# Softmax probabilities of a sliding-window attention turned by DMA transposes instead of TensorE

## The edit

The four TensorE transposes of a step and their semaphore are gone. SyncE issues one DMA transpose from `PB` to a new SBUF tile `PTR` in the slot where TensorE had turned it, once the exponentials are there and VectorE has read the last contents of `PTR`; VectorE's two mask products read `PTR` instead of PSUM, and ScalarE waits for the DMA's end before it overwrites `PB`.

```diff
+        PTR = sb("ptr", [128, 4, 128], BF16)
...
-        s.sc, s.pt, s.av, s.op = sem("sc"), sem("pt"), sem("av"), sem("op")
+        s.sc, s.av, s.op = sem("sc"), sem("av"), sem("op")
...
+        s.ptd = sem("ptd")
...
-                if 31 <= sl <= 45 and (sl - 31) % 2 == 0:
-                    i = (sl - 31) // 2
-                    if i == 0:
-                        pe.wait_ge(s.cvar, k + 1)
-                    else:
-                        pe.wait_ge(s.pte, 8 * k + i)
-                    pe.wait_ge(s.ex, 8 * k + i + 1)
-                    ptb = bank(6).bitcast(BF16)
-                    for h in range(4):
-                        ins = pe.transpose(ptb[:, h * 128:(h + 1) * 128], PB[:, h, :], IDB[:])
-                    ins.then_inc(s.pt, 1)
...
                     if 8 * k + i > 0:
-                        act.wait_ge(s.pt, 8 * k + i)
+                        act.wait_ge(s.ptd, 16 * (8 * k + i))
                     act.wait_ge(s.nm, 8 * k + i + 1)
...
                     c = 8 * k + i
-                    ptb = bank(6).bitcast(BF16)[:, 0:512].rearrange("p (h q) -> p h q", h=4)
-                    dve.wait_ge(s.pt, c + 1)
+                    dve.wait_ge(s.ptd, 16 * (c + 1))
                     if c > 0:
                         dve.wait_ge(s.av, c)
-                    dve.tensor_tensor(PTC[:], ptb, rep(MCUR[:], 4, 128), ALU.mult)
-                    dve.tensor_tensor(PTP[:], ptb, rep(MPRV[:], 4, 128), ALU.mult).then_inc(s.pte, 1)
+                    dve.tensor_tensor(PTC[:], PTR[:], rep(MCUR[:], 4, 128), ALU.mult)
+                    dve.tensor_tensor(PTP[:], PTR[:], rep(MPRV[:], 4, 128), ALU.mult).then_inc(s.pte, 1)
...
+                if 31 <= sl <= 45 and (sl - 31) % 2 == 0:
+                    c = 8 * k + (sl - 31) // 2
+                    sp.wait_ge(s.ex, c + 1)
+                    if c > 0:
+                        sp.wait_ge(s.pte, c)
+                    sp.dma_start_transpose(PTR[:], PB[:].rearrange("p h j -> p (h j)")).then_inc(s.ptd, 16)
```

## The computation

```python
D_MODEL, BATCH, SEQ, DEPTH, D_FF = 1024, 8, 4096, 2, 2816
HEAD_DIM, N_Q_HEADS, N_KV_HEADS, WINDOW, BLK = 64, 8, 2, 128, 128

def sliding_window_attention_sinks(q, k, v, sinks):
    ...
    kw, vw = banded(k), banded(v)         # previous block + current block
    scores = jnp.einsum("bnqkgd,bnjkd->bnkgqj", qb, kw).astype(jnp.float32) * (1.0 / math.sqrt(d))
    ...
    mask = (rel >= 0)[None] & (rel < WINDOW)[None] & (k_pos >= 0)  # (nblk, BLK, 2BLK)
    scores = jnp.where(mask[None, :, None, None], scores, NEG_BIG)
    sink = sinks.astype(jnp.float32).reshape(1, 1, kvh, grp, 1, 1)
    m = jnp.maximum(jnp.max(scores, axis=-1, keepdims=True), sink)
    p = jnp.exp(scores - m)
    p = p / (jnp.sum(p, axis=-1, keepdims=True) + jnp.exp(sink - m))
    o = jnp.einsum("bnkgqj,bnjkd->bnqkgd", p.astype(v.dtype), vw)
    return o.reshape(bsz, s, h * d)

for l in range(DEPTH):
    x = x + 0.5 * rms_norm(swiglu(rms_norm(x, ffn1_pre_g[l]), ffn1_w_gu[l], ffn1_w_down[l]), ffn1_post_g[l])
    ...
    x = x + rms_norm(y @ w_out[l], mix_post_g[l])
    x = x + 0.5 * rms_norm(swiglu(rms_norm(x, ffn2_pre_g[l]), ffn2_w_gu[l], ffn2_w_down[l]), ffn2_post_g[l])
```

## Where the time went without the edit

| | |
|---|---|
| time, median of 3 runs | 5006.31 us (4992.22 to 5009.87) |
| profiled execution, its own time | 4999.1 us |
| its span, slowest core (6) | 4997.6 us; the cores 4962.8 to 4997.6 us |
| mean granted TensorE clock, core 6 | 0.970 |
| TensorE matmuls busy | 4580.8 us (92%) |
| VectorE busy | 2976.2 us (60%) |
| ScalarE busy | 2057.5 us (41%) |
| DMA queue of SyncE | 65.7% of 16 engines' span |
| chain that ended last | PE 66%, DMA 8%, DVE 8%, issue 7%, ACT 5% |

### One profiled run, no edit

How to read it: one execution, slowest core, us unless ns; L and a number is a source line. 1 busy time by engine, 2 the same in 40 slices (tenths; PEclk the granted TensorE clock), 3 DMA queues, 4 the chain that set the end, 5 groups by cost and what they waited for, 6 DMA issues and landing times.

```text
span 4997.6 us, 75452 instructions; the slowest of 8 cores (4962.8 to 4997.6 us)
## 1 busy us (share of the span) xinstructions
PE 4580.8 (92%) x22019; PEld 2092.1 (42%) x22464; DVE 2976.2 (60%) x4965; ACT 2057.5 (41%) x4305; POOL 506.0 (10%) x989
## 2 busy tenths in 40 slices
PE   4688878999999999999999999999999999999979
PEld 2333333444444444444444444444444444444434
DVE  1227573756657565574756657475665747576663
ACT  3555473544444444444433333333333333333431
POOL 0010101001111100111001111110111110110110
PEclk8898989999999999999999999999999999999989
DMA  7886677777877778787765656555565655555524
GB/s 170 246 271 197 187 226 222 237 237 223 258 228 229 224 232 259 222 256 225 225 208 176 182 162 189 162 159 175 164 184 162 186 165 171 166 162 171 156 89 160
DMA packets 624766, 990.00 MB, mean 198 GB/s; under 512 B 298352, under 2 KB 406896, under 8 KB 624368
## 3 DMA queue, kind: packets, MB, share of 16 engines
q1 hardware_dynamic: 624368, 985.15, 65.7%
HBM read 811.99 MB, written 114.29 MB: 185 GB/s over the span
## 4 chain that ended last, share of the span: by engine, by line
PE 66%; DMA 8%; DVE 8%; issue 7%; ACT 5%; SPq 3%; POOL 1%; DVEq 0%; ACTq 0%; POOLq 0%
PE ps L460 20%; PE ps L472 18%; PE ps L491 11%; PE ps L518 7%; PE ps L665 4%; DMA st<-ffn_w_gu 3%; PE ps L503 3%; DMA st<-ffn_w_down 2%; DVE mf L966 2%; DMA xnt<-xb 1%; DMA st<-w_in 1%; DVE x L944 1%; POOL sm L1187 1%; ACT xnt L762 1%; PE ps L615 1%
## 5 line engine op out<-in xcount | busy, mean ns | idle before, releaser
L460 PE MATMUL ps<-xnt,fw 128*128 128x512 bf16 x5500 | 1369.3, 390 | 257.0 <-DVE t L921 148.0
L472 PE MATMUL ps<-xnt,fw 128*128 128x512 bf16 x5499 | 1335.7, 383 | 8.5 <-issue 1.5
L921 DVE SCALAR_TENSOR_TENSOR t<-t,ps 128x512 f32<-128x512 f32 x704 | 481.9, 684 | 840.3 <-ACT t L694 838.7
L491 PE MATMUL ps<-fw,ht 128*128 128x512 bf16 x3876 | 885.4, 383 | 65.5 <-DVE t L935 59.2
L460 PEld LDWEIGHTS ps<-xnt,fw 128*128 128x128 bf16 x5632 | 546.3, 100 | 927.3 <-issue 337.0
L472 PEld LDWEIGHTS ps<-xnt,fw 128*128 128x128 bf16 x5632 | 557.8, 99 | 689.3 <-issue 43.6
L694 ACT ACTIVATE t<-ps 128x512 f32<-128x512 f32 x704 | 415.4, 594 | 1012.4 <-PE ps L460 995.7
L966 DVE SCALAR_TENSOR_TENSOR mf<-cin,par,mf 128x512 f32<-128x512 bf16 x960 | 661.1, 744 | 0.0
L491 PEld LDWEIGHTS ps<-fw,ht 128*128 128x128 bf16 x3968 | 387.9, 99 | 552.9 <-issue 110.3
L927 DVE TENSOR_TENSOR ht<-t,ps 128x512 bf16<-128x512 f32 x682 | 468.9, 688 | 170.1 <-PE ps L472 134.4
L1183 POOL TENSOR_SCALAR sm<-sm 128x1 f32<-128x1 f32 x256 | 69.3, 271 | 3268.6 <-ACT xnt L762 1893.7
(11 more groups left out here) (151 smaller groups left out, 3431.6 us busy)
## 6 DMA issues: line engine op xcount, KB each, us to landing
fw<-scr_gu SPq DMA_DIRECT2D x648, 512.0 KB, 5.0
fw<-scr_dn SPq DMA_DIRECT2D x290, 512.0 KB, 4.2
st<-ffn_w_gu SPq DMA_DIRECT2D x176, 512.0 KB, 7.4
st<-ffn_w_down SPq DMA_DIRECT2D x80, 512.0 KB, 7.2
scr_gu<-st SPq DMA_DIRECT2D x54, 512.0 KB, 5.4
mw<-scr_w SPq DMA_DIRECT2D x48, 512.0 KB, 3.7
scr_gu<-fw SPq DMA_DIRECT2D x34, 512.0 KB, 5.0
x<-x SPq DMA_DIRECT2D x32, 512.0 KB, 7.2
```

What stands on the lines that cost most here:

```text
L460: ins = pe.matmul(bank(bg), w[:, kc * 256 + (j % 2) * 128:kc * 256 + (j % 2) * 128 + 128], xnt[:, kc, :], start=kc == 0, stop=kc == 7)
L472: ins = pe.matmul(bank(bg + 1), w[:, kc * 256 + (j % 2) * 128:kc * 256 + (j % 2) * 128 + 128], xnt[:, kc, :], start=kc == 0, stop=kc == 7)
L491: ins = pe.matmul(bank(fbank(f) + t), ht(f)[:, 4 * q + jl, t * 128:(t + 1) * 128], w[:, jl * 512:(jl + 1) * 512], start=q == 0 and jl == 0 ...
L921: dve.scalar_tensor_tensor(tt, tt, 1.0, bank(fbank(f) + 2 * (j % 2)), ALU.add, ALU.mult).then_inc(s.q, 1)
```

## Expected

It took TensorE's own instructions to set the pace; -24 us in roomy mixers and +20 us in squeezed ones sum to -4 us, in the noise, hence 5003 us, range 4975 to 5055 us.

## Measured

New time over old: 1.012, so slower.

The changed kernel is slower than the kernel before: ratio 1.012, 95% interval 1.007 to 1.0169. The forecast was 5003 us with 4975 to 5055 us as the range; the ratio puts the time at 1.012 x 5001.7 = 5062 us (5001.7 us is the median of four runs of the kernel before), while the two quickest runs, 5039 us, lie inside the range.

A forecast was written before the change was run, and what follows sets the result against it.

The forecast's parts named there:

- The gain: TensorE in the 13 roomy mixers: removing four transposes saves 0.23 us a step, 24 us over 104 steps.
- The side point: VectorE's mask products may get cheaper reading from SBUF, but VectorE isn't the limit; no size given.
- so it is hidden: Roomy mixers: the DMA transpose costs nothing, with 3 us to spare at the mask, almost none at the exponentials.
- the 4.1 us: Time from issue to landing of an existing DMA transpose of the same size, taken for the added ones.
- The price named for the other side: Landings of 6 us or more stall ScalarE and VectorE, 0.8 us a step over 128 steps, about 5090 us; slower 0.33.
- The squeezed mixers: Three mixers with 5.7 us steps: the new loop takes about 5.7 us or more, so time is lost.
- the same loss of 0.8 us a step: Squeezed mixers, each step: 0.2 us less for removed work and 1 us more for the loop.
- The sum of 20 us: Total loss in the three squeezed mixers: 24 steps x 0.8 us, about 20 us.

## Review

### Why the prediction was wrong

It forecast 5003 us, no change to speak of; the kernel became slower, by a ratio of 1.012 (1.007 to 1.0169) and by 38 +- 4 us, 0.76%, on the mean span of the cores. The main cause is the place of the new DMAs in SyncE's order in layer 1, where the same queue and ScalarE are also needed for staging, casting and storing weights: with TensorE's transposes left in use and the same DMA transposes added for nobody, the kernel took 36 +- 2 us more, all of it in layer 1. That is about half of what the change costs before its saving of some 30 us is taken off; the other half, some 32 us, is left to the engines that wait for the landings (both estimates from the books below). By the lag behind the kernel before, the changed kernel has lost 46 us at the end of layer 1 and none in layer 2, where the staging is over. With the DMA transposes in layer 2 alone the kernel is 15 +- 2 us faster than before. That it is the staging, and not something else that layer 1 has, is argued from where ScalarE waits; no run moved the staging.

**The gain was right.** The prediction took 0.23 us a step for the four TensorE transposes, 24 us in the 104 steps of the 13 roomy mixers (those in which a slot stands behind each feed-forward unit). Layer 2 gave back 12 us in the changed kernel and 15 us with the transposes there alone, 0.19 to 0.24 us for each of 64 steps. It was also right that a transpose is hidden in roomy steps of layer 2: ScalarE waited for landings there too, 11 us in 56 steps on the mean of the cores, but each pass's steps became shorter, by 0.7 to 1.3 us over seven. The side point that VectorE's masks might get cheaper from SBUF did not come true: the mask product of 128x512 took 414 ns from PSUM and 416 ns from SBUF, while a product of the same size with f32 operands, one of them in PSUM, took 688 ns. The Trainium skill, "VectorE: DVE Perf Modes", section "Why PSUM operands drop a tier", says that an operand in PSUM caps an operation at the mode 2x_1P, and at 1x for fp32. By that rule a 16-bit operand in PSUM may still run at twice the fp32 rate, and the trace agrees.

**The step that failed: "so it is hidden", for all roomy mixers.** The prediction compared the landing of another transpose, 4.1 us, with the slack of one step of layer 2, and put the cost in roomy mixers at nothing. The six roomy mixers of layer 1, passes 2 to 7, were to gain 11 us (48 x 0.23) and lost 21 us. The landing was longer than taken, 4.8 to 5.5 us on the mean and 7.7 us or more for one in ten. Reading the 4.1 us by layer would not have shown it, as it is 4.1 us in both. One single tile held the exponentials, so ScalarE sat idle for 78.8 us in layer 1 before them on the slowest core (58 to 79 us on the eight), and TensorE's wait for exponentials rose from 26.7 to 55.5 us (slowest core before and after). Yet that wait was the smaller part. With two tiles for the exponentials it was gone, and of 38 us 27 +- 2 were left, 20 of the 21 us of passes 2 to 7 among them. With two tiles for the turned values as well, by which SyncE is held for less time and VectorE has more room, 8 +- 1.5 us were left, and passes 2 to 7 cost 4 us. The price named for the other side named long landings and the stalls of ScalarE and VectorE, which came, but spread them over both layers and left out SyncE's order; its sum is off as well, since 0.8 us x 128 on 5006 us is 5109 us, not 5090.

**The step that was missing: what SyncE's place in the order costs.** The prediction asked when the transpose would land and never what stands behind it in SyncE's program; it put this at nothing without a reason. The transposes added for nobody cost 36 +- 2 us, 18 us of it in passes 2 to 7 with no engine but SyncE waiting for them. SyncE's waits alone, without any DMA, cost 9 +- 2 us (14 us by the lag), the DMAs without these waits 13 +- 2 us (7 us by the lag), and 14 us come only with both. Why the two together cost more than their sum is open. In passes 0 and 1, where the staging is just in time, ScalarE's wait for the staged down weights rose from 19.4 to 34.9 us.

**The squeezed mixers: right in one of three.** The prediction gave passes 0, 1 and 15, whose mixers lie in half as many units, the same loss of 0.8 us a step, from a loop of exponentials, landing and next exponentials in one tile, about as long as a step of pass 0. In pass 0 this came true: seven steps took 8.5 us longer, but only 0.8 us longer with the transposes that nobody waits for. In pass 1 a step has 7.1 us, not 5.7, so the loop had room; still seven steps took 15.1 us longer, 11.5 us with the unused transposes and 9.6 us with SyncE's waits alone. There it was SyncE's order. In pass 15, as short as pass 0, they took 0.7 us longer, since its landings are 2.7 us. The sum of 20 us came near the 24 us of passes 0 and 1 by chance.

**The books.** The added transposes and holds cost 36 us (measured). The removed TensorE work is worth 0.24 us a step by the run with layer 2 alone, some 30 us over 128 steps (an estimate). That makes 6 us. The changed kernel's other 32 us of 38 are what the unused transposes do not have, engines that wait for the landing, and what that adds to SyncE's hold (by subtraction, not shown by itself). 30 us went away with the two pairs of tiles; how much of them is ScalarE's wait, VectorE's wait and SyncE's shorter hold can't be split by these runs, since the second pair of tiles changes the last two together.

### What to carry to other kernels

Moving work from a busy engine to a DMA queue adds a wait to that queue's in-order issuer: ask what stands behind it there, and price it with a run in which the DMAs are added and nobody uses them. Take a landing from a DMA with the same things issued ahead of it, by stage and with its tail; a queue that is also staging weights landed the same small transfer in 5 us instead of 3.5. A single buffer between a compute engine and a DMA needs slack for the long landings, and if a stage of the kernel has the slack and another hasn't, make the move in that stage alone.

### What the runs showed of the hardware that was not expected

In the changed kernel a DMA transpose of 128x512 16-bit values from SBUF to SBUF holds SyncE's issue for 1.19 us (the median of 512 KB weight loads: 0.32 us), and on core 0 lands in 2.3 us at best, 10.8 us at worst. Four TensorE transposes of 128x128 inside a busy stream held TensorE for only 0.23 us together.
